# GpSimd's fetches of expert rows, each held back until the one four fetches ahead of it has landed

## The chip, the cores and the metric

One Trainium2 chip; the kernel runs on one of its cores. The metric is the device time of one execution, in microseconds (us).

## The reference, cut to what matters

One layer of a streaming encoder over 1,152 tokens (1,024 of a prompt and 8 sequences of 16), all float32: an input projection, gated linear attention beside stick-breaking attention, gates, an output projection and layer norm, and then a retrieval of experts, which is the part that the change touches:

```python
def peer_block(h, peer_wq, peer_keys, peer_u, peer_v):
    n = h.shape[0]
    q = (h @ peer_wq).reshape(n, PEER_HEADS, 2, PEER_HALF)
    s = jnp.einsum('nhpd,hpkd->nhpk', q, peer_keys).astype(jnp.float32)
    sc, ix = lax.top_k(s, PEER_TOPK)
    ...
    top, pos = lax.top_k(cand, PEER_TOPK)
    eid = jnp.take_along_axis(cid, pos, axis=-1)
    g = jax.nn.softmax(top, axis=-1)
    act = jax.nn.gelu(jnp.einsum('nhkd,nd->nhk', peer_u[eid], h).astype(jnp.float32))
    w = (g * act).astype(h.dtype)
    return jnp.einsum('nhk,nhkd->nd', w, peer_v[eid])
```

Each token picks 8 heads x 16 = 128 of 16,384 experts. An expert is one row of 1,024 floats in `peer_u` and one in `peer_v`. So 2 x 128 rows of 4 KB are read for each of 1,152 tokens: 1.2 GB.

## The kernel before

The tokens are nine tiles of 128, in three groups of three tiles. For each group the dense stages run in order (norm, stick, gla, mix, res, select) on PE, ACT and DVE, with weights streamed by SP through `w_ring`. The last stage, select, names the experts of a tile. The retrieval (class `Peer`) runs beside the dense stages of the next group, and after the last group by itself. Every engine has one instruction queue, written out in a fixed order: PE, ACT and DVE take the retrieval's instructions in slots between their dense work, 128 slots to a tile. A late row therefore also holds up the dense instructions that stand behind its consumer.

Rows come in by indirect DMAs that GpSimd issues, 2,304 in all, each of 128 rows (one for each partition, 512 KB):

- `fetch_u(n)` (line 2448) brings, for one of the 128 expert places of a tile, the `peer_u` row of each of the 128 tokens. DVE's `dot` (line 2618) multiplies it with the tokens and sums: 1.22 us. Slot n has dot n. GpSimd issues fetch n six slots (`AHEAD`) before its dot in its own order.
- `fetch_v(j, k)` (line 2456) brings the 128 `peer_v` rows of one token. They come in pairs: PE's `add_values` (line 2516) waits for both and adds them up, weighted, in 4 matmuls (8 in the trace), in PSUM.

In GpSimd's order about one pair of v fetches stands behind every second u fetch, so that the two kinds alternate roughly u, u, v, v.

There are 14 buffers: seven for u (`u_ring`, NU = 7) and seven for v (`v_ring`, NV = 7). At the start, u rows use all of them; at the end, v rows do. Before a fetch, `left` waits until the previous user of its buffer has been consumed: on `dot_done`, which DVE's dots count up, or on `v_used`, which PE's pairs count up. Each buffer has a semaphore of its own for landings (`u_in`, `v_in`), which `buffer` returns with the count that tells of this fetch. Besides that GpSimd waits for the ids of a tile, and it issues a few direct loads and stores (`h2`, `x1`, `g2`, `ln2`, the result `y`). Nothing in the kernel before bounds how many fetches are under way but the buffers.

Of the kernel before, what the change touches and what calls it, by code (L numbers as in the profile page):

```python
# [97 lines left out]
class Arena:  # L98


    def __init__(self, nc, at, end):
        self.nc, self.at, self.end = nc, at, end

    def sb(self, name, shape, dt=F32):
        size = {F32: 4, BF16: 2, U32: 4}[dt]
        for n in shape[1:]:
            size *= n
        t = self.nc.alloc_sbuf_tensor_at(name, shape, dt, offset=self.at)
        self.at += -(-size // 32) * 32
        assert self.at <= self.end, (name, self.at - self.end)  # L110
        return t
# [71 lines left out]
def rows(a):  # L183
    return a.rearrange("(t p) n -> t p n", p=P)


class Kernel:
# [50 lines left out]
    def sem(self, name):  # L238
        self.n_sems += 1
        return self.ctx.enter_context(self.nc.semaphore(name))  # L240
# [2091 lines left out]
class Peer:  # L2332
# [2 lines left out]

    REFILL = 16
    SUMS_AT = 4
    WEIGH_AT, END_AT, FIRST, SPAN = 5, (8, 9, 11, 12, 14, 15), 12, 114  # L2340
    IDS_AT = (18,) + (9,) * (TILES - 1)
# [1 line left out]
    def __init__(self, K):  # L2343
        self.K = K
        sem = K.sem
        room = K.early()
        sb = lambda name, shape, dt=F32: room.sb("peer_" + name, shape, dt)
        self.u_ring, self.v_ring = sb("u_ring", [P, NU, D]), sb("v_ring", [P, NV, D])
        self.h2, self.x1, self.g2, self.ln2, self.prod = sb("h2", [P, 2, D]), sb("x1", [P, D]), sb("g2", [P, D]), sb("ln2", [P, 2 * D]), sb("prod", [P, D])
        self.lone = sb("lone", [P, 31 + 2 * self.REFILL * 32 + 32])  # L2350
        self.dots, self.act_v, self.w, self.wT = sb("dots", [P, 2, SLOTS]), sb("act_v", [P, SLOTS]), sb("w", [P, SLOTS]), sb("wT", [P, P])
        self.small = sb("stats", [P, 2, 6]), sb("mv", [P, 2]), *(sb(n, [P, 1]) for n in "vyt")
        K.select.place(sb)
        self.u_in, self.v_in = [sem(f"u_in{r}") for r in range(NU)], [sem(f"v_in{r}") for r in range(NV)]
        self.h2_in, self.x1_in, self.g2_in, self.ln2_in, self.y_out = [sem(f"peer_h2_in{n}") for n in range(2)], sem("peer_x1_in"), sem("peer_g2_in"), sem("peer_ln2_in"), sem("peer_y_out")
        self.copies, self.h2_there = 0, sem("peer_h2_there")
        self.place, self.last_out = self.places(), sem("peer_last_out")
        (self.zeroed, self.dot_done, self.gelu_done, self.w_ready, self.lone_ready, self.v_used, self.summed, self.steps, self.finish_steps, self.ended) = (
            sem("peer_" + n) for n in ("zeroed", "dot_done", "gelu_done", "w_ready", "lone_ready", "v_used", "summed", "steps", "finish_steps", "ended"))
# [21 lines left out]
    def left(self, pool, kind, n):  # L2381

        had = self.place[kind, n][2]
        if had is not None and had[0] == "u":
            pool.wait_ge(self.dot_done, had[1] + 1)
        elif had is not None:
            pool.wait_ge(self.v_used, had[1] // 2 + 1)

    def by_banks(self, s):

        return self.K.dots_beside(s) not in ("stick", "gla")
# [22 lines left out]
    def gpsimd(self, pool):  # L2414
        K = self.K
        pool.wait_ge(K.stage_done, 4 * K.stage(GROUPS[0], "select"))
        pool.memset(self.lone[:, :], 0.0).then_inc(self.zeroed, 1)  # L2417

        def load_h2(j):
            if j >= 2:  # L2420
                pool.wait_ge(self.dot_done, SLOTS * (j - 1))
            group = [g for g in GROUPS if g.first <= j][-1]
            pool.wait_ge(K.stage_done, 4 * K.stage(group, "select"))
            pool.dma_start(self.h2[:, j % 2, :], rows(K.h2)[ORDER[j]]).then_inc(self.h2_in[j % 2], 16)

        def load_g2(j):
            if self.g2_loads(j) == (self.g2_loads(j - 1) if j else 0):
                return
            if ORDER[j] == PTILES:
                for s in range(SEQS):  # L2430
                    pool.dma_start(self.g2[s * NEW:(s + 1) * NEW, :], K.mod_rows[1 + s][5 * D:6 * D].partition_broadcast(NEW)).then_inc(self.g2_in, 16)
            else:
                pool.dma_start(self.g2[:, :], K.mod_rows[0][5 * D:6 * D].partition_broadcast(P)).then_inc(self.g2_in, 16)

        def load_x1(j):
            pool.dma_start(self.x1[:, :], rows(K.x1)[ORDER[j]]).then_inc(self.x1_in, 16)

        def store(j):
            pool.wait_ge(self.ended, j + 1)
            pool.dma_start(rows(K.y_out)[ORDER[j]], self.x1[:, :]).then_inc(self.y_out, 16)  # L2440

        def fetch_u(n):
            j, k = n // SLOTS, n % SLOTS
            if k % TOPK == 0:
                pool.wait_ge(K.select.named, PEER_HEADS * j + k // TOPK + 1)
            self.left(pool, "u", n)
            buffer, loaded, _ = self.buffer("u", n)
            pool.indirect_dma_start(buffer, None, K.A["peer_u"], bass.IndirectOffsetOnAxis(ap=K.ids_of[:, j % CHOSEN, k:k + 1], axis=0)).then_inc(loaded, 16)  # L2448

        def fetch_v(j, k):  # L2450
            m, t = P * j + k, self.token(k)
            if k == 0:
                pool.wait_ge(self.F.kept, self.F.at["ids", j])
            self.left(pool, "v", m)
            buffer, loaded, _ = self.buffer("v", m)
            pool.indirect_dma_start(buffer, None, K.A["peer_v"], bass.IndirectOffsetOnAxis(ap=K.ids_of_turned[:, j % CHOSEN, t:t + 1], axis=0)).then_inc(loaded, 16)  # L2456

        load_h2(0)
        for s in range(-AHEAD, SLOTS * (TILES + 1)):
            if s == 0:  # L2460
                load_g2(0)
                pool.dma_start(self.ln2[:, :], K.A["ln2"][0].partition_broadcast(P)).then_inc(self.ln2_in, 16)
                load_x1(0)
            n = s + AHEAD
            if n < SLOTS * TILES:
                firsts = [g.first for g in GROUPS]
                if n % SLOTS == 0 and n and n // SLOTS in firsts:
                    load_h2(n // SLOTS)
                fetch_u(n)
                if n % SLOTS == 20 and n // SLOTS + 1 < TILES and n // SLOTS + 1 not in firsts:  # L2470
                    load_h2(n // SLOTS + 1)
            j, k = (s + AHEAD - 1) // SLOTS - 1, (s + AHEAD - 1) % SLOTS
            if 0 <= j < TILES:
                for i in range(P // 2):
                    if self.value_slot(i) == k:
                        fetch_v(j, 2 * i)
                        fetch_v(j, 2 * i + 1)
            if s >= 2 * SLOTS and s % SLOTS == 48:
                j = s // SLOTS - 2
                store(j)  # L2480
                if j + 1 < TILES:
                    load_g2(j + 1)
            if s >= 2 * SLOTS and s % SLOTS == 72 and s // SLOTS - 1 < TILES:
                j = s // SLOTS - 1
                pool.wait_ge(self.y_out, 16 * j)
                load_x1(j)
        pool.wait_ge(self.y_out, 16 * (TILES - 1))
        for m in range(TILES * P - NU - NV, TILES * P):
            pool.wait_ge(*self.buffer("v", m)[1:])
# [14 lines left out]
    def add_values(self, pe, j, i):  # L2504
# [6 lines left out]
        for c in range(2):  # L2511
            for b in range(2):
                m = P * j + 2 * i + b
                strip = 64 * c + 32 * b
                mark = 31 + 32 * (m % (2 * self.REFILL))
                last = pe.matmul(self.F.psum[strip:strip + 32, :], self.lone[:, mark - at:mark - at + 32], self.buffer("v", m)[0][:, c * HALF:(c + 1) * HALF],  # L2516
# [36 lines left out]
    def set_alone(self, act, j, r):  # L2553
# [5 lines left out]
        if n >= 2:  # L2559
            act.wait_ge(self.v_used, 8 * (n - 1))  # L2560
        here = 31 + 32 * self.REFILL * (r % 2)
        marks = self.lone[:, here:here + 32 * self.REFILL].rearrange("p (i b s) -> p i b s", i=8, s=32)[:, :, :, 0]
        weights = self.wT[:, 64 * (r // 4):64 * (r // 4) + 64].rearrange("p (b i) -> p i b", b=2)[:, 8 * (r % 4):8 * (r % 4) + 8, :]
# [277 lines left out]
```

## Time and profile before

| | |
|---|---|
| median of three runs | 4746.52 us (4745.65 to 4753.04) |
| the profiled execution | 4729.62 us, span 4727.6 us |
| mean granted clock of TensorE | 0.816 |
| busy | PE 3424.4, DVE 2747.0, POOL (GpSimd) 2412.2, ACT 932.4 us |
| DMA | 1580.58 MB, mean 334 GB/s |
| fetches | u 1,089 + 63, v 1,089 + 63 |

The span runs from the first instruction to the last, and stages in it have different limits, so shares of the whole tell little about one stage. GpSimd's busy time is the issue of DMAs, about 0.94 us each; the transfer itself follows behind and isn't in it. Idle time in front of an instruction is put down to the one whose signal came last. "Issue" there means that nothing in the profile explains it, and "remote" an update whose author the profile doesn't tell. In the table of fetches, 63 of each kind use a buffer of the other kind's ring.

### The profile page before, as it was taken

The page shows a single profiled execution, that of the slowest core. Times are in us where ns is not written, and L with a number is a line of the kernel's source. Part 1 is how long each engine was busy: PE and PEld are TensorE (multiplying, and loading weights), DVE is VectorE, ACT ScalarE, POOL GpSimd, SP SyncE. Part 2 cuts the span into 40 slices and gives each one's busy share as a digit, 9 for nine tenths or more (in the row PEclk, how much of TensorE's full clock was granted, in tenths as well). Part 3 has the DMA queues.
Part 4 walks back from the last instruction along what each step waited for, and adds up shares of the span by engine and source line. Part 5 has one row for each costly group of instructions (what it writes and reads, how often), then busy time and mean ns, then how long its engine had stood idle before and what let it go on. Part 6 is the DMA issues. An engine that isn't in the chain of part 4 may idle for free.

```text
span 4727.6 us, 46578 instructions
## 1 busy us (share of the span) xinstructions
PE 3424.4 (72%) x16090; PEld 1698.3 (36%) x16090; DVE 2747.0 (58%) x6580; ACT 932.4 (20%) x2008; POOL 2412.2 (51%) x2378
## 2 busy tenths in 40 slices
PE   7989999878888799778889798897733333333345
PEld 4556755545545453334444365443300000000000
DVE  3443312789867654787766777546875576554420
ACT  3552310134422200114445322000100000000000
POOL 0000000244476655566766766555566676666665
PEclk8999999989988899889999898998855555555566
DMA  8774442678899999999999999999999999999998
GB/s 318 278 253 187 159 158 82 249 280 270 288 378 350 357 410 420 385 395 361 379 360 349 356 372 375 374 420 396 335 388 371 379 377 374 369 379 374 381 365 322
DMA packets 445319, 1580.58 MB, mean 334 GB/s; under 512 B 48328, under 2 KB 87624, under 8 KB 434720
## 3 DMA queue, kind: packets, MB, share of 16 engines
q0 software_dynamic: 340816, 1291.47, 71.3%
q1 hardware_dynamic: 100640, 278.20, 15.9%
q10 hardware_dynamic: 3632, 7.94, 0.5%
q8 instruction: 131, 2.15, 0.2%
q14 instruction: 100, 0.82, 0.0%
HBM read 1527.99 MB, written 49.43 MB: 334 GB/s over the span
## 4 chain that ended last, share of the span: by engine, by line
PE 41%; DVE 17%; POOL 15%; issue 12%; DMA 9%; another core or an unknown queue 4%; ACT 2%; SPq 0%; ACTq 0%; DVEq 0%; POOLq 0%
PE wide L1852 7%; POOL peer_v_ring L2456 7%; POOL peer_u_ring L2448 6%; PE bank L2516 5%; DMA peer_v_ring<-in_peer_v,expertsT 4%; DVE peer_u_ring L2618 4%; PE wide L769 4%; PE wide L2159 3%; PE wide L1420 3%; PE wide L1408 3%; PE wide L834 2%; PE bank L1852 2%; PE wide L779 1%; PE wide L844 1%
## 5 line engine op out<-in xcount | busy, mean ns | idle before, releaser
L2448 POOL DMA_INDIRECT peer_u_ring<-in_peer_u,experts x1089 | 1130.1, 1038 | 724.7 <-DVE peer_u_ring L2618 403.6
L2516 PE MATMUL bank<-peer_v_ring,peer_lone 128*32 128x512 f32 x4356 | 810.3, 811 | 892.5 <-DMA peer_v_ring<-in_peer_v,expertsT 691.2
L2456 POOL DMA_INDIRECT peer_v_ring<-in_peer_v,expertsT x1089 | 1108.0, 1017 | 612.8 <-issue 287.9
L2618 DVE SCALAR_TENSOR_TENSOR peer_u_ring<-peer_u_ring,wide 128x1024 f32<-128x1024 f32 x680 | 818.9, 1218 | 611.8 <-DMA peer_u_ring<-in_peer_u,experts 502.2
L2516 PEld LDWEIGHTS bank<-peer_v_ring,peer_lone 128*32 128x32 f32 x4356 | 111.1, 123 | 1439.1 <-issue 1373.8
L2618 DVE SCALAR_TENSOR_TENSOR peer_u_ring<-peer_u_ring,peer_h 128x1024 f32<-128x1024 f32 x409 | 491.6, 1219 | 27.5 <-ACTq L283 9.9
L2159 PE MATMUL wide<-mT,w_ring 128*128 128x384 f32 x768 | 267.1, 498 | 12.0 <-DMA w_ring<-in_weights 10.9
L769 PE MATMUL wide<-hT,w_ring 128*128 128x384 f32 x768 | 269.0, 498 | 5.3 <-DVE sb_hide L2732 3.1
L1420 PE MATMUL wide<-w_ring,hT 128*128 128x256 f32 x1152 | 264.7, 387 | 2.6 <-DVE gla_v L1746 2.6
L2417 POOL MEMSET peer_lone<- 128x1087 f32 x1 | 1.0, 1004 | 492.5 <-SPq L283 492.5
L1420 PEld LDWEIGHTS wide<-w_ring,hT 128*128 128x128 f32 x1152 | 219.0, 193 | 64.1 <-issue 34.8
L1852 PE MATMUL wide<-hT,w_ring 128*128 128x384 f32 x576 | 199.1, 499 | 5.5 <-SPq L283 5.5
L1177 DVE SCALAR_TENSOR_TENSOR sb_l<-sb_z,sb_l 128x768 f32<-128x768 f32 (+2 forms) x120 | 95.6, 797 | 180.7 <-ACT sb_l L1053 175.1
L2159 PEld LDWEIGHTS wide<-mT,w_ring 128*128 128x128 f32 x768 | 143.1, 193 | 133.2 <-issue 46.4
L1185 DVE TENSOR_TENSOR sb_z<-sb_z,wide 128x768 f32<-128x768 f32 (+2 forms) x120 | 95.1, 792 | 154.5 <-PE wide L834 93.0
L769 PEld LDWEIGHTS wide<-hT,w_ring 128*128 128x128 f32 x768 | 144.7, 194 | 106.7 <-issue 18.8
L834 PE MATMUL wide<-sb_l,from_here 128*128 128x384 f32 (+2 forms) x480 | 159.3, 456 | 26.9 <-DVE sb_l L1177 18.2
L844 PE MATMUL wide<-sb_l,before 128*128 128x384 f32 (+2 forms) x384 | 129.5, 462 | 63.7 <-DVE sb_z L1185 42.4
L779 PEld LDWEIGHTS wide<-w_ring,hT 128*128 128x128 f32 x1152 | 141.5, 196 | 17.9 <-issue 9.3
L1852 PEld LDWEIGHTS wide<-hT,w_ring 128*128 128x128 f32 x576 | 109.6, 194 | 98.3 <-issue 24.4
L779 PE MATMUL wide<-w_ring,hT 128*128 128x128 f32 x1152 | 144.2, 280 | 0.0
L1408 PE MATMUL wide<-hT,w_ring 128*128 128x384 f32 x384 | 142.1, 528 | 0.0
(311 smaller groups left out, 4774.1 us busy)
## 6 DMA issues: line engine op xcount, KB each, us to landing
w_ring<-in_weights SPq DMA_DIRECT2D x312, 512.0 KB
sb_kc<-in_kcT POOLq DMA_DIRECT2D x16, 2048.0 KB, 8.3
sb_vc<-in_vc POOLq DMA_DIRECT2D x16, 2048.0 KB, 9.1
peer_u_ring<-in_peer_u,experts POOLq DMA_INDIRECT x1089
peer_v_ring<-in_peer_v,expertsT POOLq DMA_INDIRECT x1089
mod_w<-in_w_ada SPq DMA_DIRECT2D x15, 1024.0 KB, 10.9
mod_w_later<-in_w_ada SPq DMA_DIRECT2D x9, 1024.0 KB, 7.4
scores<-sel_sc SPq DMA_DIRECT2D x6, 1024.0 KB
```

Source lines behind the costliest of these rows:

```text
L769: last = pe.matmul(out[:, 0:G.T], w[:, k, :], K.hT[:, k, 0:G.T], start=(k == 0), stop=(k == KC - 1))
L779: last = pe.matmul(out[:, i * P:(i + 1) * P], K.hT[:, k, i * P:(i + 1) * P], w[:, k, :], start=(k == 0), stop=(k == KC - 1))
L834: last = pe.matmul(r[:, h, c0:G.W], K.from_here[:, :], self.l[:, n % self.NL, h, c0:G.W], start=clears, stop=True, skip_group_check=True)
L844: last = pe.matmul(r[:, h, c0:G.W], K.before[:, :], self.l[:, n % self.NL, h, c0:G.W], start=False, stop=True, skip_group_check=True)
L1408: last = pe.matmul(out[:, 0:G.T], w[:, k, :], K.hT[:, k, 0:G.T], start=(k == 0), stop=(k == KC - 1))
L1420: last = pe.matmul(out[:, i * DV:(i + 1) * DV], K.hT[:, k, n * P:(n + 1) * P], halves[k // 4][:, k % 4, :], start=(k == 0), stop=(k == KC ...
L1852: last = pe.matmul(out[:, 0:G.T], w[:, k, :], x[:, k, 0:G.T], start=(k == 0), stop=(k == KC - 1))
L2159: last = pe.matmul(out[:, 0:G.T], w[:, k, :], K.mT[:, k, 0:G.T], start=(k == 0), stop=(k == KC - 1))
L2448: pool.indirect_dma_start(buffer, None, K.A["peer_u"], bass.IndirectOffsetOnAxis(ap=K.ids_of[:, j % CHOSEN, k:k + 1], axis=0)).then_inc(lo ...
L2456: pool.indirect_dma_start(buffer, None, K.A["peer_v"], bass.IndirectOffsetOnAxis(ap=K.ids_of_turned[:, j % CHOSEN, t:t + 1], axis=0)).then ...
L2516: last = pe.matmul(self.F.psum[strip:strip + 32, :], self.lone[:, mark - at:mark - at + 32], self.buffer("v", m)[0][:, c * HALF:(c + 1) * ...
L2618: dve.scalar_tensor_tensor(u, u, 1.0, h2, ALU.mult, ALU.mult, accum_out=self.dots[:, j % 2, k:k + 1]).then_inc(self.dot_done, 1)
```

## The change

A list `flown` keeps the order of all fetches, u and v alike, at the time the program is written out. Ahead of each fetch, behind the wait for its buffer, GpSimd now also waits for the landing of the fetch four places back in that order, on that fetch's own landing semaphore.

```diff
-    REFILL = 16
+    REFILL, FLYING = 16, 4
...
+        self.flown = []
...
+    def take_off(self, pool, kind, n):
+
+        if len(self.flown) >= self.FLYING:
+            pool.wait_ge(*self.buffer(*self.flown[-self.FLYING])[1:])
+        self.flown.append((kind, n))
...
             self.left(pool, "u", n)
+            self.take_off(pool, "u", n)
             buffer, loaded, _ = self.buffer("u", n)
...
             self.left(pool, "v", m)
+            self.take_off(pool, "v", m)
             buffer, loaded, _ = self.buffer("v", m)
```

## Rows read from the trace of the kernel before

**Rows 1.** The page: engine table (share, instructions) and lines of the 40 slices.

```profile
PE 3424.4 (72%) x16090; PEld 1698.3 (36%) x16090; DVE 2747.0 (58%) x6580; ACT 932.4 (20%) x2008; POOL 2412.2 (51%) x2378
...
PEclk8999999989988899889999898998855555555566
DMA  8774442678899999999999999999999999999998
```

**Rows 2.** Stretches: length, busy (instructions) by engine, PEclk, DMA share, GB/s.

```profile
1182.00:3546.00 2364.00, 1954.42 (x8613) 994.41 (x8611) 1624.38 (x3959) 557.94 (x1184) 1481.00 (x1401) 0.90 0.97 372
1641.00:1860.00 219.00, 204.37 (x777) 100.19 (x775) 110.82 (x197) 14.05 (x27) 131.45 (x140) 0.99 1.02 414
3048.00:3154.00 106.00, 106.00 (x412) 50.51 (x411) 45.30 (x78) 4.27 (x11) 67.84 (x74) 1.00 1.02 417
3546.00:4705.00 1159.00, 445.14 (x1905) 59.61 (x1901) 549.64 (x1242) 23.34 (x78) 782.23 (x825) 0.53 0.97 374
```

**Rows 3.** Waits by engine, 3546 to 4728: us in total, times, longest.

```profile
PE bank L2516 <- DMA peer_v_ring<-in_peer_v,expertsT: 526.3, 160, 10.3
DVE peer_u_ring L2618 <- DMA peer_u_ring<-in_peer_u,experts: 355.9, 143, 5.6
```

**Rows 4.** Timeline from 4221: start, us, engine, line, operation, tiles, idle before and releaser.

```profile
4221.14 0.94 POOL L2456 DMA_INDIRECT peer_v_ring<-in_peer_v,expertsT  x1 [3.94 <-PE bank L2516]
...
4222.39 0.94 POOL L2448 DMA_INDIRECT peer_u_ring<-in_peer_u,experts  x1 [0.30 <-issue]
4223.63 0.94 POOL L2448 DMA_INDIRECT peer_u_ring<-in_peer_u,experts  x1 [0.30 <-issue]
4224.88 0.94 POOL L2456 DMA_INDIRECT peer_v_ring<-in_peer_v,expertsT  x1 [0.30 <-issue]
...
4225.41 1.93 PE L2516 MATMUL bank<-peer_v_ring,peer_lone 128*32 128x512 f32 x8 [4.75 <-DMA peer_v_ring<-in_peer_v,expertsT]
4226.13 0.94 POOL L2456 DMA_INDIRECT peer_v_ring<-in_peer_v,expertsT  x1 [0.30 <-issue]
4227.37 0.94 POOL L2448 DMA_INDIRECT peer_u_ring<-in_peer_u,experts  x1 [0.30 <-issue]
4227.56 1.22 DVE L2618 SCALAR_TENSOR_TENSOR peer_u_ring<-peer_u_ring,wide 128x1024 f32<-128x1024 f32 x1 [5.23 <-DMA peer_u_ring<-in_peer_u,experts]
...
4232.41 1.94 PE L2516 MATMUL bank<-peer_v_ring,peer_lone 128*32 128x512 f32 x8 [5.07 <-DMA peer_v_ring<-in_peer_v,expertsT]
...
4233.85 1.22 DVE L2618 SCALAR_TENSOR_TENSOR peer_u_ring<-peer_u_ring,wide 128x1024 f32<-128x1024 f32 x1 [3.81 <-DMA peer_u_ring<-in_peer_u,experts]
```

**Rows 5.** GpSimd's waits, 3546 to 4705.

```profile
POOL peer_v_ring L2456 <- remote: 78.5, 34, 4.4
POOL peer_v_ring L2456 <- PE bank L2516: 47.6, 26, 4.4
```

**Rows 6.** Timeline of GpSimd: the fourteenth and the fifteenth fetch of all.

```profile
904.61 1.12 POOL L2448 DMA_INDIRECT peer_v_ring<-in_peer_u,experts  x1 [0.30 <-issue]
906.04 0.94 POOL L2448 DMA_INDIRECT peer_u_ring<-in_peer_u,experts  x1 [0.30 <-issue]
```

**Rows 7.** The chain that ended last, one piece: start, us, what.

```profile
4221.14 4.13 DMA peer_v_ring<-in_peer_v,expertsT
```

**Rows 8.** Waits by engine, 1182 to 3546.

```profile
POOL peer_u_ring L2448 <- DVE peer_u_ring L2618: 315.7, 141, 14.0
...
PE bank L2516 <- DMA peer_v_ring<-in_peer_v,expertsT: 164.9, 52, 10.4
...
DVE peer_u_ring L2618 <- DMA peer_u_ring<-in_peer_u,experts: 148.8, 58, 9.5
POOL peer_v_ring L2456 <- PE bank L2516: 142.1, 80, 9.5
```

**Rows 9.** Timeline in the middle: one fetch and its dot.

```profile
1746.26 0.94 POOL L2448 DMA_INDIRECT peer_u_ring<-in_peer_u,experts  x1 [0.30 <-issue]
...
1754.12 1.22 DVE L2618 SCALAR_TENSOR_TENSOR peer_u_ring<-peer_u_ring,wide 128x1024 f32<-128x1024 f32 x1 [3.72 <-DMA peer_u_ring<-in_peer_u,experts]
```

## The prediction, made before the changed kernel was timed

> **What bounds the kernel now.** I read the page's tables first [rows 1]. The busiest engine, PE, is busy for 72% of the span, but in the last three quarters the DMA line stands at 9, and the clock line tells where the work changes: TensorE's granted clock is 0.8 to 0.9 and more for as long as the dense layers run, and falls to 0.5 when only the expert fetches, the DVE dots and a few matmuls are left (0.5 of full speed is the 1.2 GHz level; ahead of it TensorE had grown idle). The table by stretches [rows 2] gives the sizes. Two parts matter:
> - The **middle**, 1182 to 3546: dense work with fetches beside it. GpSimd starts 1401 instructions there, nearly all fetches, one every 1.69 us.
> - The **tail**, 3546 to 4705 (the last fetch starts there; 23 us of drain follow): 825 in 1159 us, one every 1.405 us. Nothing but fetches sets the end here: DVE's dots and PE's value matmuls stand idle for 356 us and 526 us until a fetch lands [rows 3].
>
> The timeline [rows 4] shows how a fetch lives. Undisturbed, GpSimd starts one every 1.245 us (0.94 busy and 0.30 between). Consumption is in order, so the pairs can be read off. The u rows fetched at 4227.37 are dotted at 4233.85, 6.5 us later. So in the running state about five fetches are in the air at that pace (6.5 / 1.245 = 5.2). Then comes a gap: GpSimd stands still for 3.94 us ahead of 4221.14, and a PE matmul is named as the one who freed it. The waits [rows 5] add these up: of 378 us between GpSimd's instructions of the tail, 825 x 0.305 = 252 us are the ordinary spacing and about 126 us are such stalls, mostly ahead of value rows (the two rows named remote and PE bank: 126.1 us in 60 waits). 1.405 is thus 1.245 plus 0.16 of stall.
>
> **The change, part by part.** Nothing is removed and nothing moved. 2,300 waits are added to GpSimd's queue (2,304 fetches less the first four), one ahead of each fetch, behind the buffer's own wait. Queued behind the waiting instruction are all later fetches of both kinds, and GpSimd's few direct loads and stores; the ones who wait for them are DVE's dots and PE's matmuls, and through them the dense work of the middle, which stands in the same queues.
> 1. *A wait that is already satisfied.* The first fourteen fetches have fresh buffers and so no buffer wait, the later ones have one, and the space between is 0.30 us in both cases [rows 6]. One more costs nothing by these rows; they are given to 0.01 us, so 825 of them hide at most 8 us in the tail. I take 0.
> 2. *A wait that holds.* With the gate, four fetches make one round: the next may start only when the one four back has landed. So a fetch takes a quarter of the time from its start to the start of what its landing releases, or GpSimd's 1.245 us if that is more. The gate binds when this loop is longer than 4 x 1.245 = 4.98 us. In the tail of today it is 6.5 us, so it will bind. What the loop becomes once there are only four in it no row shows directly, since the queue gets shorter too. The bounds come from the restart after the stall [rows 4]. The fetch of 4221.14 had nearly nothing ahead of it and its matmul starts at 4225.41: 4.27 us (the chain gives 4.13 to the landing [rows 7]). The one of 4222.39, with one or two ahead, is dotted at 4227.56: 5.17 us. The one of 4226.13 has exactly three ahead that have not landed (4222.39, 4223.63, 4224.88), which is the gate's state, and its matmul starts at 4232.41: 6.28 us. By quarters that is 1.07 (so GpSimd's 1.245), 1.29 and 1.57 us per fetch. The last row is nearest, but its three had just come through a restart and were slow; the middle one had fewer ahead. I take 5.9 us, nearer to the row with three: 1.475 us per fetch. In the tail 825 x (1.475 - 1.405) = **+58 us**. The bounds: 825 x (1.245 - 1.405) = -132 us and 825 x (1.57 - 1.405) = +136 us. In either number the stalls are gone: at 1.475 us a fetch GpSimd has 0.23 us more for each than it needs, and seven value buffers are 14 fetches apart, so a free signal that comes 3.9 us late (14 x 0.23 = 3.2 us) is nearly covered. If they stayed in full, 0.16 x 825 = 132 us would come on top of whatever the loop gives.
>  The Trainium skill (DMA: Bandwidth & Descriptors, Anatomy of one DMA — SWDGE (gpsimd) path) gives 2.0 us plus bytes / 436e3 for one such transfer, 3.2 us for 512 KB, an estimate from that page. With the 0.94 us of the issue that is a loop of 4.1 us, which agrees with the lone fetch (4.27) and not with the loaded ones (5.17 to 6.5); by the rule the gate would cost nothing.
> 3. *The middle.* The dense work sets the pace here over long stretches: GpSimd waits 316 us for dots and 142 us for matmuls to free a buffer [rows 8], and a gate behind such a wait is hidden by it. 1.69 us a fetch is slower than the 1.475 to 1.57 of the gate. It isn't hidden where dots wait for rows: DVE 149 us and PE 165 us of the middle [rows 8], and much of it in two stretches in which the projections' weights share the DMA engines, 1641 to 1860 and 3048 to 3154 [rows 2]: 140 in 219 us (1.56 each) and 74 in 106 us (1.43 each), DMA share 1.02. The rows fetched at 1746.26 are dotted at 1754.12 [rows 9], 7.9 us with four or five in the air; if it stayed so long with four, a quarter would be 1.96 us. Most of it is queueing behind work that must be done anyway, so four deep should keep the same DMA engines busy. Lower bound 0; upper bound 1.96 a fetch in both stretches: 214 x 1.96 - 325 = +94 us. I take **+20 us**, nearer to the lower, since the total there is the DMA engines' own rate (414 and 417 GB/s) and not a lack of requests.
> 4. *Start and drain.* The first dots and the 23 us behind the last fetch: 0.
>
> Sum: +58 + 20 = +78 us on the profiled execution's 4729.6 us (its span is 4727.6), 4808. The median of the runs shown is 4746.5, 17 us over that execution; on that basis 4825 us, **1.6% slower**.
>
> **The rivals.**
> - *A, the gate smooths (faster).* The stalls may be what a deep queue makes: 126 us by 3.9 us is one stall in some 25 fetches, each after a run at full pace, and the restart finds the air nearly empty. If four in the air keep the free signals of PE in time and the queue still never runs dry, the tail goes at nearly GpSimd's pace. Full price -132 us; with 1.30 us a fetch, 825 x (1.30 - 1.405) = -87, and nothing in the middle: 4660. For it: after the restart GpSimd goes on at 1.245 us and the loop settles, 6.28 and 6.5 us [rows 4], so the DMA engines can follow that pace. Against it: 6.28 us with three ahead. It decides from the point where the loop is under 5.6 us.
> - *B, the gate hardly binds (same).* The loop shortens to the 4.98 us at which it is hidden, but the stalls stay, since they come from PE's side: 4745. This is what the rule of the Trainium skill quoted above would make of it. For it: the lone fetch's 4.27 us.
> - *C, the middle becomes fetch bound too (much slower).* If a loop of 6.3 us or more holds under the weights' traffic, 1.96 us in the two stretches (+94) and 1.57 in the tail (+136): 4746.5 + 230 = 4977; the case begins at some 4890. For it: 7.9 us. Against: the share of 1.02.
>
> **How the numbers follow.** The forecast 0.54, C 0.08, B 0.12, A 0.26. The likeliest case alone reaches from 4765 to 4890 (loops of 5.7 to 6.2 us, middle 0 to 50). The range that should hold 8 in 10 takes in B and the nearer half of A and ends short of C's upper half: 4665 to 4910. A measurement of this kernel tells about 0.2% (9 us) from no change. Faster 0.27, same 0.11, slower 0.62.
>
> **What the profile of the changed kernel would show.** In the tail the space before a fetch is no longer 0.30 but mostly 0.4 to 0.7, ended by the landing of an earlier fetch; the stalls of 3 to 4 us named after PE are gone or rare; start to dot is 5.7 to 6.2 us instead of 6.5; 825 fetches take 1190 to 1240 us. In the middle GpSimd's waits for dots shrink by what the gate takes, and DVE's and PE's waits for rows grow by some 20 us. The prediction is wrong if the loop falls under 5.6 us (then A), if PE-named stalls stay beside the gate, or if dense matmuls or dots of the middle wait longer by far more than 20 us.

## The result: 9.0% slower, in the middle as much as in the tail

The median is 5173.01 us (5157.64 to 5187.65, ten runs) against 4746.09 us (4729.36 to 4765.26, ten runs) of the kernel before on the same chip: a ratio of 1.0895, 95% interval 1.0873 to 1.0917, so +427 us. The forecast was 4825 in a range of 4665 to 4910: the direction is right, the size is not, and the time lies beyond the whole range and beyond rival C's 4977.

First the page of the changed kernel. PE, DVE and GpSimd do as much work as before [rows 1], in a span of 5157.1 us instead of 4727.6. But the DMA line has 8s and 9s as before: a tenth of this line is too coarse to show what happened.

```profile
span 5157.1 us, 48788 instructions
PE 3491.8 (68%) x16090; PEld 1709.6 (33%) x16090; DVE 2755.2 (53%) x6580; ACT 934.0 (18%) x2008; POOL 2380.4 (46%) x2378
PEclk9999999899888998899999898989555555555555
DMA  8765434788999999999989999999999999999998
```

The table by stretches is fine enough if its borders are the same work in both kernels. I take the starts of the 207th, the 1,489th and the last fetch, to within 2 us: 1,282 fetches beside dense work (the middle) and 815 almost without it (the tail). Columns as in [rows 2]. The kernel before:

```profile
1375.00:3550.00 2175.00, 1794.79 (x7872) 910.63 (x7864) 1481.27 (x3638) 482.77 (x1055) 1370.76 (x1306) 0.90 0.98 377
3550.00:4706.00 1156.00, 445.41 (x1901) 59.61 (x1901) 546.26 (x1235) 23.11 (x77) 780.75 (x824) 0.54 0.97 375
```

and the changed one:

```profile
1375.00:3795.00 2420.00, 1853.12 (x7848) 927.25 (x7846) 1482.63 (x3631) 484.65 (x1055) 1349.17 (x1306) 0.87 0.94 339
3795.00:5136.00 1341.00, 454.97 (x1901) 55.51 (x1901) 551.17 (x1240) 23.11 (x77) 772.88 (x824) 0.51 0.91 323
```

The 207th fetch starts at 1375 in both, and some 21 us of drain follow the last in both. So the whole difference of the two spans, 429.5 us, lies in two numbers: **+245 us in the middle** (2420 - 2175; 1.697 us a fetch became 1.888) and **+185 us in the tail** (1341 - 1156; 1.418 became 1.645). Busy times hardly differ; the bytes moved are the same, at 339 instead of 377 GB/s and 323 instead of 375.

GpSimd's waits in the middle (us in total, times, longest) say who holds the fetches: the landing of an earlier one. The waits for dots, 315.7 us in [rows 8], are 272.2 within the borders used here. The kernel before:

```profile
POOL peer_u_ring L2448 <- DVE peer_u_ring L2618: 272.2, 127, 9.3
```

In the changed kernel they are 82.5:

```profile
POOL peer_v_ring L2465 <- DMA peer_v_ring<-in_peer_v,expertsT: 317.3, 211, 4.6
POOL peer_u_ring L2456 <- DMA peer_u_ring<-in_peer_u,experts: 256.1, 178, 5.0
POOL peer_u_ring L2456 <- issue: 159.9, 374, 3.6
POOL peer_v_ring L2465 <- issue: 157.7, 375, 3.0
POOL peer_u_ring L2456 <- DVE peer_u_ring L2627: 82.5, 61, 4.9
```

The consumers of the same stretch wait for rows that much longer. In the kernel before PE's and DVE's waits were 165 and 149 us [rows 8] (153 and 150 within these borders), in this one:

```profile
PE bank L2525 <- DMA peer_v_ring<-in_peer_v,expertsT: 427.9, 145, 15.6
DVE peer_u_ring L2627 <- DMA peer_u_ring<-in_peer_u,experts: 334.4, 115, 10.7
```

One turn of the loop stands in the chain that ended last (start, us, what), changed kernel, tail:

```profile
4499.35 5.62 DMA peer_v_ring<-in_peer_v,expertsT
4504.97 0.02 issue
4504.99 0.02 POOLq L2393
4505.01 0.73 issue
4505.73 0.88 POOL peer_u_ring L2456
```

The fetch of 4499.35 lands 5.62 us later, the gate's wait (line 2393) sees it at once, and the fetch that it holds back starts only at 4505.73: **0.76 us after the landing**. The timeline shows that this fetch is the fourth behind:

```profile
4499.35 0.94 POOL L2465 DMA_INDIRECT peer_v_ring<-in_peer_v,expertsT  x1 [0.63 <-issue]
4500.67 0.94 POOL L2456 DMA_INDIRECT peer_u_ring<-in_peer_u,experts  x1 [0.39 <-issue]
4501.91 0.94 POOL L2456 DMA_INDIRECT peer_u_ring<-in_peer_u,experts  x1 [0.30 <-issue]
4503.77 0.94 POOL L2456 DMA_INDIRECT peer_u_ring<-in_peer_u,experts  x1 [0.92 <-issue]
4505.73 0.94 POOL L2456 DMA_INDIRECT peer_u_ring<-in_peer_u,experts  x1 [1.02 <-DMA peer_v_ring<-in_peer_v,expertsT]
```

What may stand between landing and start shows in the instruction count, 48,788 against 46,578. In these traces no fetch carries more than one wait. Where the buffer's wait and the gate's wait stand ahead of one fetch, the fetch carries the first one in the text, the buffer's, and the gate's becomes a separate instruction: GpSimd's queue has 2,308 separate waits (98 before), 2,290 of them the gate's. Whether that is why the start comes 0.76 us after the landing is tried below.

From the signals that each fetch's landing leaves in the trace, the mean time from start to landing is 5.83 us in the tail and 6.80 in the middle. Added to the 0.76 and divided by four: (5.83 + 0.76) / 4 = 1.648 and (6.80 + 0.76) / 4 = 1.890, against the measured 1.645 and 1.888. The gate's waits also tell how often the gate is what holds. Where all of a landing's signals are in the trace, the wait ends within 0.06 us of the landing for 96% of the tail's fetches (of 597) and 89% of the middle's (of 626). So the loop sets the pace nearly throughout the tail and for the most part in the middle; the rest of the middle's fetches are held by something else, such as the waits for dots above, and the match to 0.1% is closer than the two means deserve.

### The profile page after: what moved, and what is told of

Its sections match the earlier page's. It is cut to its first block, busy times and chain, and to the rows that moved or that the text cites. A ratio compares the mean times of both kernels' runs of the same rounds, so it can differ in the third digit from the quotient of the medians.

```text
span 5157.1 us, 48788 instructions
## 1 busy us (share of the span) xinstructions
PE 3491.8 (68%) x16090; PEld 1709.6 (33%) x16090; DVE 2755.2 (53%) x6580; ACT 934.0 (18%) x2008; POOL 2380.4 (46%) x2378
## 4 chain that ended last, share of the span: by engine, by line
DMA 43%; PE 23%; issue 14%; DVE 12%; POOL 6%; ACT 2%; POOLq 0%; SPq 0%; PEld 0%; DVEq 0%; PEldq 0%; ACTq 0%
DMA peer_v_ring<-in_peer_v,expertsT 23%; DMA peer_u_ring<-in_peer_u,experts 17%; PE wide L1852 4%; DVE peer_u_ring L2627 3%; POOL peer_v_ring L2465 3%; POOL peer_u_ring L2456 3%; PE wide L769 3%; PE wide L2159 2%; PE wide L1420 2%; PE wide L1408 2%; PE bank L2525 2%; DMA peer_u_ring<-in_peer_v,expertsT 1%; PE wide L834 1%; PE wide L779 1%; PE bank L1852 1%
## 5 line engine op out<-in xcount | busy, mean ns | idle before, releaser
L2525 PE MATMUL bank<-peer_v_ring,peer_lone 128*32 128x512 f32 x4356 | 839.8, 845 | 1327.1 <-DMA peer_v_ring<-in_peer_v,expertsT 1254.5
L2456 POOL DMA_INDIRECT peer_u_ring<-in_peer_u,experts x1089 | 1108.1, 1018 | 929.4 <-DMA peer_u_ring<-in_peer_u,experts 383.8
L1994 PE MATMUL wide<-w_ring,mT 128*128 128x512 f32 x288 | 136.7, 629 | 9.1 <-DMA w_ring<-in_weights 8.8
```

Source lines behind the costliest of these rows:

```text
L1994: last = pe.matmul(out[:, :], K.mT[:, k, i * P:(i + 1) * P], w[4 * c + k // 2][:, k % 2, :], start=(k == 0), stop=(k == KC - 1))
```

## The experiments

My theory after the result: the time is the loop's, (landing + wake-up) / 4, in both parts. (Wake-up is the time from the landing to the start of the fetch that waited for it.) Rivals: the waits cost by being there, the queue's order of waits does it, or the tail's slowness works back on the middle.

### How deep: two to fourteen fetches in the air

```diff
-    REFILL, FLYING = 16, 4
+    REFILL, FLYING = 16, 5     # 6, 14, 3, 2 in the others
```

Five:

> The gate looks five fetches back instead of four. Theory L: transfer to landing stays near 6 us or grows a little with the queue (6.3), plus 0.76 us, over five: 1.35 to 1.42 us per fetch in the tail (before: 1.405) and 1.65 to 1.7 in the middle (before: 1.69): 4740 to 4800 us. Theory D (badly fed engines) expects the same direction but a smaller step, 4850 to 4950. A rival that blames the wait instruction itself (theory W: each wait put in front of a fetch costs, however far back it looks) expects no change from 5173.

Six:

> The gate looks six fetches back. Theory L: (6.5 + 0.76) / 6 = 1.21 us, under GpSimd's own 1.245, so the gate binds only in the middle's crowded stretches: 4735 to 4770 us, no difference from before that can be told, or a gain of some 0.5% if the gate spares the stalls that PE's late signals make. Theory W: 5173. Theory D: 4780 to 4850.

Fourteen, where the buffers' own waits already tell of every landing that the gate asks for:

> The gate looks fourteen fetches back, as many as there are buffers, so the landing it asks for has always been seen when the buffer's own wait is over: 2,290 wait instructions that never hold anything. Theory L and theory D: 4746 us, no change. Theory W: slower, up to 0.5 us for each fetch that had to wait for its buffer (0.5 x some 350 = 175 us: 4920), because the fetch is then dispatched behind a separate wait; where the queue is running the separate wait is overlapped and costs nothing.

Three and two:

> Three in the air. Theory L with a loop that hardly depends on how many are in the air (6.66 us): 2.2 us per fetch in the tail and some 6300 us in all. Theory L with a loop that gets shorter when fewer are queued (two ahead: 5.05 us from start to consumer in the trace of before, with the longer wake-up 5.7): 1.9 us per fetch and some 5750 us. Theory D without noise: the lone fetch's 4.13 + 0.76 = 4.9 us over three, 1.63 us per fetch, no slower than with four (5173).

> Two in the air, which measures the loop with one ahead. Loop 6.66 us as with four: 3.3 us per fetch and some 8500 us. Loop of 5.2 to 5.6 us, since only one is queued ahead: 2.6 to 2.8 us per fetch and 6900 to 7350 us. Lone-fetch loop 4.9 us: 2.45 us and some 6550 us.

Measured, with the two parts by the same borders (per fetch: length / 1,282 and / 815). Chips differ a little, so each ratio is to the kernel before as timed on the same chip: 4724.77 us for two and three, 4746.09 for four, 4722.01 for five, six and fourteen.

| in the air | time, us | ratio to before (95%) | middle, per fetch | tail, per fetch | tail, x depth | tail, landing + 0.76 |
|---|---|---|---|---|---|---|
| 2 | 7396.9 (one run) | 1.566 | 2.887 | 2.655 | 5.31 | 4.53 + 0.76 = 5.29 |
| 3 | 5887.65 (one run) | 1.246 | 2.214 | 1.985 | 5.96 | 5.17 + 0.76 = 5.93 |
| 4 (the change) | 5173.01 | 1.0895 (1.0873 to 1.0917) | 1.888 | 1.645 | 6.58 | 5.83 + 0.76 = 6.59 |
| 5 | 4796.98 | 1.0157 (1.0130 to 1.0184) | 1.739 | 1.433 | 7.17 | |
| 6 | 4748.66 | 1.0062 (1.0042 to 1.0083) | 1.707 | 1.420 | | |
| 14 | 4738.35 | 1.0026 (1.0010 to 1.0042) | 1.704 | 1.422 | | |
| no gate | 4722.01 to 4746.09 | 1 | 1.697 | 1.418 | | |

The stretches of the kernel with two in the air, which was the sharpest test of the loop (columns as above):

```profile
1510.00:5211.00 3701.00, 2151.19 (x7822) 1033.98 (x7824) 1487.00 (x3621) 480.15 (x1044) 1314.15 (x1306) 0.75 0.70 221
5211.00:7375.00 2164.00, 461.47 (x1908) 55.96 (x1901) 549.94 (x1228) 23.08 (x77) 769.27 (x824) 0.50 0.67 200
```

The DMA engines are a third idle here. What follows: landing plus 0.76 us, over the depth, gives the tail's pace at two, three and four. The loop itself grows with the depth by some 0.63 us for each fetch more in the air (5.31, 5.96, 6.58). That each waits behind the others in the same DMA engines is a likely reason, not a shown one. No gate, and no depth from six up, brought the tail below 1.42 us a fetch. With six, the stretch of the tail is that of the kernel before, 1,156 us, to 1 us:

```profile
3564.00:4721.00 1157.00, 448.23 (x1901) 57.93 (x1893) 549.52 (x1244) 23.34 (x78) 774.99 (x824) 0.53 0.98 375
```

From six on the gate is not what sets the pace; five is treated below. 2,290 waits that never hold (fourteen) cost 0.26% (0.10 to 0.42), some 12 us.

### The order of the two waits

If the separate instruction is what makes the wake-up slow, the gate's wait should be carried by the fetch and the buffer's wait be the separate one.

```diff
-            self.left(pool, "u", n)
             self.take_off(pool, "u", n)
+            self.left(pool, "u", n)
...
-            self.left(pool, "v", m)
             self.take_off(pool, "v", m)
+            self.left(pool, "v", m)
```

The first wait in the text is the one that the fetch carries.

> The gate of four stays; only the order of the two waits ahead of a fetch is turned round, so that the landing is the wait that the fetch instruction itself carries and the buffer's wait is the separate instruction before it. In the changed kernel the fetch starts 0.76 us after the landing it waited for, while before the change it started 0.26 us after the PE signal it waited for. Theory L (the round of four is a closed loop, and its length over four is the time per fetch): the loop loses 0.5 us, 6.66 to 6.2 us in the tail, so 1.54 instead of 1.66 us per fetch and 0.12 us less for each of some 2,200 fetches: 4890 to 4930 us in all. Theory D (what costs is that four in the air leave the DMA engines badly fed, whatever the wake-up takes): the transfer gets longer by what the wake-up saves, 5100 to 5170 us. If the wake-up is not a matter of which wait is carried, it stays 0.76 us and the time 5170.

Measured 5042.36 us, 1.0671 (1.0630 to 1.0711). The same place in the chain, with the turned order:

```profile
4504.15 0.02 POOLq L2386
4504.17 0.21 issue
4504.38 0.93 POOL peer_u_ring L2456
```

The landing that is waited for is at 4504.12, the fetch starts 0.26 us later. The separate wait (line 2386, for the buffer) is recorded right behind the landing in this kernel too, though it waits for another signal; what differs is what follows it, 0.23 us to the fetch (median of 485 fetches of the tail that the gate held and whose landing is fully recorded) instead of 0.74 (of 573 in the changed kernel). From landing to start that is 0.26 and 0.76 us. Its stretches:

```profile
1378.00:3738.00 2360.00, 1845.27 (x7851) 925.08 (x7849) 1479.46 (x3629) 484.33 (x1055) 1363.75 (x1306) 0.87 0.95 347
3738.00:5016.00 1278.00, 455.54 (x1893) 55.34 (x1893) 550.22 (x1240) 23.09 (x77) 774.33 (x823) 0.51 0.94 339
```

The loop became shorter by 0.31 us (6.58 to 6.27), not by the full 0.50, because landings now take 6.01 us instead of 5.83. Fetches that come closer together may queue longer; no run separates that. So the separate instruction costs 60 us in the middle and 63 in the tail between these two traces. They come from two chips; by the ratios (1.0895 and 1.0671) it is 106 of the 427 us, and the other 320 are the depth.

The same turn at five and at fourteen:

> Five in the air, and the landing is the wait that the fetch instruction carries (wake-up 0.26 us instead of 0.76). With four in the air this order took 0.08 us per fetch off the tail (1.65 to 1.57), two thirds of what the shorter wake-up would give by itself. Theory L: the loop is then 6.3 to 6.5 us, over five 1.27 to 1.30 us per fetch in the tail, under the 1.419 of the kernel before, because PE's late signals (61% of them more than 0.15 us late before, 1% with four in the air) and the stalls they make are gone; the middle near 1.69: 4620 to 4700 us, faster than before. Rival S: with five in the air the late signals are there (36% late in the run with five) and the stalls stay: 4750 to 4790, hardly better than the first run with five, 4797.

> Fourteen back, a landing that has always been seen, but with the order of the waits turned round: the landing is the wait that the fetch instruction carries, and the buffer's wait is the separate instruction ahead of it. If the 0.5 us between the two wake-ups (0.26 and 0.76 us) belongs to a wait that stands in a separate instruction, whatever it waits for, every fetch that must wait for its buffer (some 350 in the kernel before) now starts 0.5 us later: its idle time before it grows by that, and the total by up to 175 us, less where the delay is hidden: 4760 to 4900. If the 0.5 us belong to landings as such: 4735 as in the run with fourteen and the other order.

Measured: 4779.39 us, 1.0118 (1.0089 to 1.0148) at five, some 18 us less than with the order of the change, though the two intervals overlap; and 4778.03, 1.0086 (1.0066 to 1.0106) at fourteen, some 28 us more than with it (1.0086 against 1.0026). At five the tail did not gain at all: 1,166 us against 1,168. Half a microsecond less in a loop of five should have given 0.1 us a fetch, and the expectation of 1.27 to 1.30 us a fetch failed. So at five the tail already stands at its floor of 1.42 to 1.43 us, and its 7.17 us are not a loop of the kind that two, three and four show. Where the gate never holds, the turned order only moves the 0.76 us to the waits for buffers (median of the 245 fetches that stood over 0.6 us and were then freed by PE or DVE; 0.26 for 283 in the other order). So which wait should be carried depends on which one holds.

### Is the middle's loss its own?

The gate only from the 1,537th fetch on, so that the middle runs free.

```diff
-        if len(self.flown) >= self.FLYING:
+        if len(self.flown) >= 1536:
```

> The gate of four stands only ahead of the last 768 fetches (from the 1,537th on), where almost nothing but fetches is left. In the changed kernel these took 1262 us against 1089 before, 173 us more. If the loss of the tail and that of the middle are separate: 4722 + 173 = 4895 us (4880 to 4915), and everything up to the 1,537th fetch as before. If a late middle is what makes the tail slow or the other way round, the number is off by more than 30 us.

Measured 4898.83 us, 1.0358 (1.0330 to 1.0387). Its stretches:

```profile
1375.00:3550.00 2175.00, 1795.57 (x7872) 911.90 (x7864) 1479.08 (x3631) 483.30 (x1055) 1366.43 (x1306) 0.90 0.97 376
3550.00:4881.00 1331.00, 458.49 (x1901) 55.69 (x1901) 553.13 (x1242) 23.10 (x77) 773.10 (x823) 0.50 0.92 326
```

The middle is that of the kernel before to the microsecond, 2175, and the tail has lost 175 of the 185 us, with 48 of its fetches still ungated. So the tail's loss needs no late middle, and it does not work back on the middle. That the middle's +245 us are made in the middle follows from this by subtraction; a gate in the middle alone was not tried.

### The weights' share in the middle

In the middle SP's weight loads use the same DMA engines. Here each load after the first round of `w_ring` brings only a quarter of the chunk's columns, once without the gate and once with four in the air.

```diff
+            cols = D if n < self.NW else D // 4
-            sp.dma_start(self.w_ring[:, n % self.NW, :], self.A["weights"][n % CHUNKS]).then_inc(self.w_in[n % self.NW], 16)
+            sp.dma_start(self.w_ring[:, n % self.NW, 0:cols], self.A["weights"][n % CHUNKS][:, 0:cols]).then_inc(self.w_in[n % self.NW], 16)
```

> No gate. From the ninth load on, SP brings only the first quarter of each weight chunk of the projections (1 KB instead of 4 KB in each partition); the other three quarters keep what an earlier chunk left there. So the layer computed is another one, with the same instructions. It is the partner of the next run. If the middle of the kernel before is set by the dense work and not by the DMA engines: 4700 to 4722 us; if the weights' traffic held it up: 4600 to 4680.

> The gate of four, with weight loads cut to a quarter as in the run before this one (the same part of the computation is changed). Theory M (in the middle the loop of four is 7.5 us and not 6.6 because the weights share the DMA engines, and that is why the gate binds there): the middle's landing time falls from 6.8 to some 6.0 us, the loop to 6.8, 1.70 us per fetch instead of 1.88, and the whole loss against the partner shrinks from 425 to some 200 to 260 us, nearly all of it in the tail. Rival (the middle loses because dense instructions behind the gate's waits come late, whatever the traffic): the loss against the partner stays 380 us or more.

Measured 4711.23 us, 0.9943 (0.9922 to 0.9963), and 5052.98, 1.0652 (1.0625 to 1.0679). Without the gate the middle hardly depends on this traffic: it is 15 us shorter, 2,160 us instead of 2,175. The gate costs 342 us between these two, 427 with full weights. That lies between the two expectations (200 to 260, and 380 or more), so neither theory accounts for it alone. First the one without the gate, then the one with it:

```profile
1364.00:3524.00 2160.00, 1789.28 (x7873) 908.20 (x7872) 1477.43 (x3632) 483.22 (x1055) 1363.74 (x1306) 0.90 0.94 347
```

```profile
1378.00:3698.00 2320.00, 1831.71 (x7849) 920.10 (x7847) 1480.94 (x3629) 484.08 (x1055) 1354.04 (x1305) 0.88 0.92 324
```

The middle loses 160 us here instead of 245. Its landings take 6.46 us instead of 6.80, and (6.46 + 0.76) / 4 = 1.805 against 1.810 measured. So three quarters of the weight traffic account for some 85 of the 245 us. Why a landing in the middle, even so, takes 6.46 us when it takes 5.83 in the tail is open; the other loads and stores of the dense stages were not tried apart.

### Were the tail's stalls worth anything?

The prediction read 1.405 us a fetch as 1.245 plus 0.16 of stall. With eight buffers for value rows instead of seven (and six for u) the stalls behind PE should go, if a lack of buffers makes them. This is the kernel before, without the gate:

```diff
-NU, NV = 7, 7
+NU, NV = 6, 8
...
-MARGIN, AHEAD, CONSTS = 14, 6, 11
+MARGIN, AHEAD, CONSTS = 14, 5, 11
```

> The kernel before without the gate, and of its fourteen buffers six instead of seven for u rows and eight instead of seven for v rows; u rows are issued five slots ahead instead of six. The 126 us of stalls in the tail come from v buffers whose free signal is late by 4 to 5 us beyond what the ring covers; one more v buffer covers 2 to 2.8 us more. If the stalls cost what they last: 30 to 80 us less in the tail, 4650 to 4700. If the DMA engines' own pace sets the tail (the stalls only give back a lead that GpSimd had gained at 1.245 us): 4722, no change, or slower if six u buffers are too few in the middle.

Measured 4809.97 us, 1.0156 (1.0133 to 1.0179).

```profile
1371.00:3614.00 2243.00, 1818.69 (x7864) 916.91 (x7864) 1478.49 (x3629) 482.93 (x1055) 1356.38 (x1307) 0.89 0.95 365
3614.00:4779.00 1165.00, 445.99 (x1893) 58.07 (x1893) 548.82 (x1242) 23.43 (x77) 776.59 (x824) 0.53 0.96 372
```

The tail is no faster (1,165 us against 1,156), and its stalls over 2 us still sum to 125 us beyond the ordinary spacing (113 in the kernel before, counted in the same way). So one more buffer did not take the stalls away, and this run alone does not tell what they cost. The +68 us are in the middle: GpSimd waits 598 us for dots over the whole kernel (404 before), with one u buffer less and u rows issued five slots ahead instead of six; the two were not tried apart.

```profile
POOL peer_u_ring L2448 <- DVE peer_u_ring L2618: 598.2, 238, 16.5
```

No kernel of these that computes the whole layer beat the kernel before; six in the air comes nearest of the gates that ever hold.

## Why the prediction was wrong, step by step

The forecast was +78 us, the measured change +427. Two terms of the sum failed: the middle's, +20 us where the trace has +245, and the tail's, +58 where it has +185.

- **A satisfied wait is free.** Nearly right. Bounded at 8 us in the tail; 2,290 of them cost 12 us over the kernel (fourteen in the air).
- **The loop in the tail, taken as 5.9 us.** The mechanism is right, the term mis-sized: 6.58 us, and 185 us instead of 58. My three rows ended at consumers' starts, and what followed a landing there was the wake-up of DVE or PE (0.14 us for the lone fetch, 4.27 less 4.13). With four in the air a landing takes 5.83 us, so 5.9 was nearly the landing alone. The wake-up of GpSimd, 0.76 us, had no term of its own. The upper bound, 6.28 us, came from a single fetch with three ahead of it, and the loop lies above it too. By the terms: 815 x (6.58 - 5.9) / 4 = 139 us, and 815 x (1.475 - 1.418) = 46 us is what is left of the 58 that I forecast (of the 825 instructions in [rows 2] some ten are other loads and stores, hence 1.418 for a fetch and not 1.405).
- **The middle, +20 us with 94 as the bound.** This step failed outright: it was +245. I compared 1.69 us a fetch with the *tail's* loop (1.475 to 1.57) and found room, but the middle has a loop of its own, 7.56 us, a quarter of which is 1.89. The row for it stood in my text, 7.9 us from a fetch to its dot [rows 9], and I let it count in two stretches of 325 us instead of in all 2,364. Even they refute the reason that I gave, that four deep would keep the DMA engines as busy. The same fetches (138 and 72, besides other DMAs) took 219 and 106 us at a share of 1.02 [rows 2], and in the changed kernel 261 and 135 us at 0.98 and 0.96:

```profile
1660.00:1921.00 261.00, 227.03 (x815) 107.91 (x813) 112.26 (x199) 14.27 (x28) 130.85 (x140) 0.93 0.98 370
3230.00:3365.00 135.00, 116.38 (x440) 54.61 (x432) 45.82 (x78) 4.65 (x11) 68.47 (x74) 0.97 0.96 348
```

 That is +71 us, under the bound of 94 that I set for these two stretches. The other 174 of the 245 us arose in the rest of the middle, for which the prediction had no term.
- **"Hidden behind the waits for dots."** The waits for dots shrank from 272 us to 82 (1,282 fetches of the middle) while those for landings came to more than 573. The first was taken as cover for the second, but the slack was there because fetches ran ahead of the dots; once a fetch comes every 1.89 us, none is left, and dots and pairs wait, with the dense work behind them.
- **The stalls go.** True for the most part: idle times over 2 us ahead of 4.3% of the tail's fetches became 2.0%, and GpSimd's waits named after PE fell to some 18 us. Their price was misread. The tail runs at 1.418 to 1.43 us a fetch without a gate, with five, six and fourteen, and with an eighth v buffer, at a DMA share of 0.96 to 0.98. I read this as the DMA engines' own pace: each of the sixteen carries 8 packets of 4 KB for a fetch, at a mean of 168 ns, 1.35 us. On that reading GpSimd's 1.245 us is a pace that the queue takes on for a while and pays back in the next stall. Five in the air with the turned order agrees: 26 idle times over 2 us instead of 35, and no less than 1.43 us a fetch. No experiment changed the size of the packets or the number of engines, so this pace of the engines is argued from their share and not shown by itself. The -132 us of the lower bound, and with them the whole of rival A, were not to be had.
- **Rival A** (0.26) had a true observation in it. In the kernel before, PE's signals that free a v buffer are recorded late: of the 204 in the tail's trace (of 237; the others are missing) 63% stand more than 0.15 us from every pair's end, with the gate none of 235. With three in the air it is none either, with five 47%, with six 74%. The stalls show that GpSimd really waits for them: 34 of the 35 over 2 us are ahead of v fetches, and each of these starts 5.5 us or more (9.3 in the median) after the pair that freed its buffer had ended. The fetch of 4221.14 [rows 4] needed the pair of 4210.02:

```profile
4210.02 1.93 PE L2516 MATMUL bank<-peer_v_ring,peer_lone 128*32 128x512 f32 x8 [3.43 <-DMA peer_v_ring<-in_peer_v,expertsT]
```

 That pair ended at 4211.95, and its signal is recorded at 4220.89, when GpSimd had stood still for 3.7 us. So a shallower queue does smooth the signals; the tail gained nothing by it at any depth tried.
- **Rival B** (0.12) is refuted: the gate binds. The lone fetch that it leaned on is not what a gate of four sees: with only one other in the air a landing takes 4.53 us, with three 5.83. The Trainium skill's formula (DMA: Bandwidth & Descriptors, Anatomy of one DMA — SWDGE (gpsimd) path) gives 3.2 us for 512 KB, an estimate, and has no term for others in the air; with the 0.94 us of the issue the lone fetch's 4.13 us agrees with it and the loaded ones do not.
- **Rival C** (0.08) had the right mechanism, "the middle becomes fetch bound too", and too small a place for it: 94 us in two stretches, where 245 arose in the whole middle.
- **The upper end of the likeliest case** was added up wrongly. A loop of 6.2 us and 50 us in the middle give 4746.5 + 825 x (1.55 - 1.405) + 50 = 4916 us, not 4890. The measured time lies beyond either.

## What to carry to other kernels

A limit on how many transfers may be in the air is a closed loop: where the limit binds, the time per transfer is (start to landing + wake-up of the issuing engine) / depth, to be worked out for every stage with that stage's own landing time, and compared with the pace at which the DMA engines already run, not with the issuing engine's best. Here the depth that costs under 1% is six. If an instruction has two waits, put the one that holds where the instruction carries it (first in the text here): it woke half a microsecond sooner here.

## What the runs showed of the hardware

- GpSimd's start after a signal: 0.26 us if the fetch carries the wait, 0.76 us if a separate instruction does.
- Each further fetch in the air adds some 0.65 us to start-to-landing in the tail: 4.53, 5.17, 5.83 us for two, three and four.
- A fetch has landed when all sixteen DMA engines have signalled, and the last is late: in the tail of the changed kernel the first signal comes after 4.19 us, the eighth after 4.82, the last after 5.83 (means of the 604 fetches whose sixteen are all in the trace). The gate therefore waits a full microsecond in which half of the engines have already signalled. The Trainium skill (DMA: Bandwidth & Descriptors, Why a DMA increments its semaphore by 16 and not by 1) says that the engines finish independently; the rows agree. A gate on part of the signals was not tried.
- Fewer bytes asked for did not make each packet quicker: a 4 KB packet took 168 ns on average in the tail of the kernel before, 184 with four in the air, 200 with three and 219 with two. The median is 159 ns in all four. What grows is the share of packets over 300 ns (some 570 ns on average): 2.0, 5.4, 9.2 and 13.3%. Why, no run shows.
- PE's signals to GpSimd are recorded up to 9 us late while GpSimd's fetches keep the DMA engines full (63% late without the gate), and in time when only four are in the air (none late). What holds them back is open.
